# Latent keys and values in three passes over high and low parts

### What does this kernel compute?

```python
def mixer_keys_values(pkv, kv_a_g, w_ukv):
    B, L, _ = pkv.shape
    kv_lat, k_rope, na_k, na_v = jnp.split(
        pkv, [KV_LORA, KV_LORA + MLA_ROPE, KV_LORA + MLA_ROPE + NA_HEADS * NA_DIM], axis=-1)
    kv = (rmsnorm(kv_lat, kv_a_g) @ w_ukv).reshape(B, L, MLA_HEADS, MLA_NOPE + MLA_V)
    k_nope, v_mla = jnp.split(kv, [MLA_NOPE], axis=-1)
    return (k_nope, k_rope, v_mla,
            na_k.reshape(B, L, NA_HEADS, NA_DIM), na_v.reshape(B, L, NA_HEADS, NA_DIM))
```

### What was edited?

The normed latent `kvlat` is split into `kv_hi` (in the second half of `h2_lo`) and `kv_lo` (in `hT_lo`), and the two halves of `w_ukv`, keys (part 0) and values (part 1), into a quarter each of `w_hi` and `w_lo`. ScalarE makes the high part of the latent ahead of its copy of `nav` 2, that of the key weights after `nav` 3 and ahead of its copy of `ur` 0, and that of the value weights after it. VectorE makes the low part of the latent behind its copy of `nav` 3, that of the key weights behind `ur` 1 and that of the value weights behind `rotq`. TensorE's keys and values run in three passes of two matmuls, six a product in place of two. Nothing else changes but the name of two semaphores.

```diff
--- before.py
+++ after.py
@@ -325,6 +325,16 @@
         attf = att[:, :, :].rearrange("p a b -> p (a b)")
         sq = attf.rearrange("p (k t) -> p k t", t=T)
         first_ones = attf[:, 0:P]
+        kv_hi = h2_lo[:, 4:8, :].rearrange("p (k a) t -> p k (a t)", k=2)
+        kv_lo = hT_lo[:, 0:2, :]
+
+        def ukv_src(part):
+
+            return ring[:, slot_of(L_UKV), 0:2048].rearrange("p (k n) -> p k n", k=2)[:, :, 512 * part:512 * (part + 1)]
+
+        def ukv_part(split, part):
+
+            return split[:, 0, part, :].rearrange("p (k n) -> p k n", k=2)
 
         ident = con[:, CON["ident"]:CON["ident"] + P]
         tri = con[:, CON["tri"]:CON["tri"] + P]
@@ -401,7 +411,7 @@
         vstep, astep = sem("vstep"), sem("astep")
         sums_copied = sem("sums_copied")
         first_sq, ctx_added, squared = sem("first_sq"), sem("ctx_added"), sem("squared")
-        ql_hi, ql_lo = sem("ql_hi"), sem("ql_lo")
+        lat_hi, lat_lo = sem("lat_hi"), sem("lat_lo")
         sumsq = sem("sumsq")
         var = sem("var")
         std = sem("std")
@@ -754,7 +764,7 @@
                 ks = slice(4 * half, 4 * half + 4)
                 for c in range(3):
                     nc.scalar.activation(chunk_part(w_hi, CHUNK1, c)[:, ks, :], chunk_src(CHUNK1, c)[:, ks, :], ACT.Copy
-                                         ).then_inc((ql_hi, chunk_hi[0])[half], 1)
+                                         ).then_inc((lat_hi, chunk_hi[0])[half], 1)
 
             def first_root(s):
                 act.wait_ge(var, NORM_STEP[0] + s + 1)
@@ -830,6 +840,15 @@
                     act.wait_ge(lat_var, 2)
                     nc.scalar.activation(rq, rq, ACT.Sqrt).then_inc(lat_std, 1)
                     nc.scalar.activation(rkv, rkv, ACT.Sqrt).then_inc(lat_std, 1)
+                if n == NAV_DONE - 2:
+                    act.wait_ge(lat_done, 5)
+                    nc.scalar.activation(kv_hi, kvlat, ACT.Copy).then_inc(lat_hi, 1)
+                if n == NAV_DONE:
+                    act.wait_ge(landed[slot_of(L_UKV)], landed_count(L_UKV))
+                    act.wait_ge(prod_ready, NAV_DONE)
+                    nc.scalar.activation(ukv_part(w_hi, 0), ukv_src(0), ACT.Copy).then_inc(lat_hi, 1)
+                if n == NAV_DONE + 1:
+                    nc.scalar.activation(ukv_part(w_hi, 1), ukv_src(1), ACT.Copy).then_inc(lat_hi, 1)
                 for c in chunks_after(CHUNK1, n):
                     act.wait_ge(prod_ready, n + 1)
                     chunk_to_hi(0, CHUNK1, c)
@@ -1180,7 +1199,7 @@
                                             start=(k == 0), stop=(k == 1))
                 last.then_inc(lat_ss, 1)
 
-            loads = {"ur": L_UQ, "kn": L_UKV, "vm": L_UKV}
+            loads = {"ur": L_UQ}
             def tile_product(stage, chunk, c, dst, x_hi, x_lo, hi_done, lo_done, passes=range(3),
                              ks=range(KD), final=2):
 
@@ -1234,7 +1253,7 @@
                     part, x = ((w_hi, hT_hi), (w_lo, hT_hi), (w_hi, hT_lo))[n]
                     for c in cs_:
                         if x is hT_hi:
-                            done = (ql_hi, chunk_hi[0])[half] if part is w_hi else (ql_lo, chunk_lo[0])[half]
+                            done = (lat_hi, chunk_hi[0])[half] if part is w_hi else (lat_lo, chunk_lo[0])[half]
                             pe.wait_ge(done, c + 1)
                         for k in range(4 * half, 4 * half + 4):
                             if part is w_hi and c == 0:
@@ -1315,16 +1334,18 @@
                     for k in range(3):
                         last = nc.tensor.matmul(dst[:, 0:T], w[:, k, at:at + P], qlat[:, k, :],
                                                 start=(k == 0), stop=(k == 2))
-                elif kind == "kn":
-                    w = ring[:, slot_of(L_UKV), 0:2048].rearrange("p (k n) -> p k n", k=2)
-                    for k in range(2):
-                        last = nc.tensor.matmul(dst[:, :], w[:, k, i * P:(i + 1) * P], kvlat[:, k, :],
-                                                start=(k == 0), stop=(k == 1))
-                elif kind == "vm":
-                    w = ring[:, slot_of(L_UKV), 0:2048].rearrange("p (k n) -> p k n", k=2)
-                    for k in range(2):
-                        last = nc.tensor.matmul(dst[:, :], kvlat[:, k, i * P:(i + 1) * P], w[:, k, 512:1024],
-                                                start=(k == 0), stop=(k == 1))
+                elif kind in ("kn", "vm"):
+                    part = int(kind == "vm")
+                    at = slice(i * P, (i + 1) * P)
+                    passes = ((w_hi, kv_hi), (w_hi, kv_lo), (w_lo, kv_hi))
+                    for m, (split, x) in enumerate(passes):
+                        if i == 0:
+                            pe.wait_ge(*((lat_hi, 5 + part), (lat_lo, 4), (lat_lo, 5 + part))[m])
+                        w = ukv_part(split, part)
+                        for k in range(2):
+                            stationary, moving = ((w[:, k, at], x[:, k, :]) if kind == "kn" else (x[:, k, at], w[:, k, :]))
+                            last = nc.tensor.matmul(dst[:, :], stationary, moving, start=(m == 0 and k == 0),
+                                                    stop=(m == 2 and k == 1))
                 elif kind == "krs":
                     pe.wait_ge(prod_d, copied(PROD, KVL_FIRST + 2)[1])
                     last = nc.tensor.matmul(dst[:, :], same, kr_parts, start=True, stop=True)
@@ -2025,9 +2046,9 @@
             def queries_to_lo(half, cs_=range(3)):
                 ks = slice(4 * half, 4 * half + 4)
                 for c in cs_:
-                    dve.wait_ge((ql_hi, chunk_hi[0])[half], c + 1)
+                    dve.wait_ge((lat_hi, chunk_hi[0])[half], c + 1)
                     low_part(chunk_part(w_lo, CHUNK1, c)[:, ks, :], chunk_src(CHUNK1, c)[:, ks, :],
-                             chunk_part(w_hi, CHUNK1, c)[:, ks, :]).then_inc((ql_lo, chunk_lo[0])[half], 1)
+                             chunk_part(w_hi, CHUNK1, c)[:, ks, :]).then_inc((lat_lo, chunk_lo[0])[half], 1)
 
             def first_var(s):
                 at = slice(s * T, (s + 1) * T)
@@ -2166,6 +2187,13 @@
                     chunk_to_lo(0, CHUNK1, c)
                 if e == "D":
                     out_of_psum(n)
+                if n == NAV_DONE - 1:
+                    dve.wait_ge(lat_hi, 4)
+                    low_part(kv_lo, kvlat, kv_hi).then_inc(lat_lo, 1)
+                if PROD[n][:2] in (("ur", 1), ("rotq", 0)):
+                    part = int(kind == "rotq")
+                    dve.wait_ge(lat_hi, 5 + part)
+                    low_part(ukv_part(w_lo, part), ukv_src(part), ukv_part(w_hi, part)).then_inc(lat_lo, 1)
 
 
             A = ATT[0]
```

### Where does the old version spend its time?

How to read it: one execution, slowest core, us unless ns; L and a number is a source line. 1 busy time by engine, 2 the same in 40 slices (tenths; PEclk the granted TensorE clock), 3 DMA queues, 4 the chain that set the end, 5 groups by cost and what they waited for, 6 DMA issues and landing times.

```text
span 764.4 us, 11513 instructions
## 1 busy us (share of the span) xinstructions
PE 738.8 (97%) x4546; PEld 519.1 (68%) x4550; DVE 408.4 (53%) x735; ACT 309.5 (40%) x555; POOL 30.1 (4%) x42
## 2 busy tenths in 40 slices
PE   8999999999998999999999999999999999999997
PEld 3597786454696344443454346877889999999885
DVE  1594704568756122211221137877768888888443
ACT  3463202555725002001110136665656666666333
POOL 0000020033000000000000000030000000000000
PEclk9999999999999999999999999999999999999999
DMA  9973123889689899999999997305305455495101
GB/s 374 397 326 118 22 88 111 291 325 377 274 336 386 316 431 426 426 412 428 427 430 420 420 427 301 111 1 214 145 1 192 157 202 204 141 422 208 69 0 56
DMA packets 19675, 199.00 MB, mean 260 GB/s; under 512 B 2192, under 2 KB 2704, under 8 KB 4016
## 3 DMA queue, kind: packets, MB, share of 16 engines
q1 hardware_dynamic: 18720, 194.82, 63.6%
q0 software_dynamic: 624, 3.28, 1.1%
q10 hardware_dynamic: 288, 0.30, 0.1%
HBM read 197.34 MB, written 1.05 MB: 260 GB/s over the span
## 4 chain that ended last, share of the span: by engine, by line
PE 79%; DMA 9%; DVE 5%; ACT 4%; issue 1%; POOL 1%; SPq 0%; ACTq 0%; DVEq 0%; POOLq 0%
PE banks L1645 12%; PE banks L1959 8%; PE banks L1195 7%; PE banks L1682 6%; DMA ring<-in_w_up 5%; PE banks L1921 5%; PE banks L1919 5%; PE banks L1915 5%; PE banks L1406 2%; PE banks L1600 2%; DMA ring<-in_w_mod 2%; PE banks L1153 2%; PE banks L1443 2%; DVE w_lo L2008 2%; PE banks L1444 2%; PE banks L1445 2%
## 5 line engine op out<-in xcount | busy, mean ns | idle before, releaser
L2008 DVE TENSOR_TENSOR w_lo<-ring,w_hi 128x1024 fp32r<-128x1024 f32 (+1 forms) x122 | 145.8, 1203 | 75.9 <-ACT w_hi L1069 25.3
L1645 PE MATMUL banks<-ring,att 128*64 128x512 f32 x448 | 113.3, 593 | 2.7 <-DMA ring<-in_w_up 2.7
L1645 PEld LDWEIGHTS banks<-ring,att 128*64 128x64 f32 x448 | 39.4, 137 | 58.0 <-issue 49.9
L769 ACT ACTIVATE w_hi<-ring 128x1024 fp32r<-128x1024 f32 x50 | 52.1, 1056 | 37.8 <-PE banks L1195 22.9
L2403 DVE TENSOR_TENSOR front<-front,banks 128x512 f32<-128x512 f32 x8 | 5.5, 688 | 95.4 <-PE banks L1645 95.4
L1064 ACT ACTIVATE w_hi<-ring 128x1024 fp32r<-128x1024 f32 x44 | 46.1, 1055 | 15.9 <-PE banks L1921 8.1
L1915 PE MATMUL banks<-h_hi,w_hi 128*128 128x256 f32 x320 | 44.9, 283 | 0.0
L1919 PE MATMUL banks<-h_hi,w_lo 128*128 128x256 f32 x320 | 44.9, 283 | 0.0
L1921 PE MATMUL banks<-h_lo,w_hi 128*128 128x256 f32 x320 | 44.9, 283 | 0.0
L1915 PEld LDWEIGHTS banks<-h_hi,w_hi 128*128 128x128 f32 x320 | 41.3, 192 | 0.0
L1919 PEld LDWEIGHTS banks<-h_hi,w_lo 128*128 128x128 f32 x320 | 41.3, 192 | 0.0
(11 more groups left out here) (381 smaller groups left out, 1479.7 us busy)
## 6 DMA issues: line engine op xcount, KB each, us to landing
ring<-in_w_up SPq DMA_DIRECT2D x21, 2048.0 KB, 9.8
ring<-in_w_mod SPq DMA_DIRECT2D x11, 2048.0 KB, 9.2
ring<-in_w_down SPq DMA_DIRECT2D x9, 2048.0 KB, 12.8
ring<-in_w_in SPq DMA_DIRECT2D x8, 2048.0 KB, 18.6
ring<-in_w_gate SPq DMA_DIRECT2D x8, 2048.0 KB, 14.7
ring<-in_w_up SPq DMA_DIRECT2D x12, 1024.0 KB, 7.8
ring<-in_w_down SPq DMA_DIRECT2D x9, 1024.0 KB, 13.2
big<-in_w_down SPq DMA_DIRECT2D x8, 1024.0 KB, 14.2
```

What stands on the lines that cost most here:

```text
L769: nc.scalar.activation(chunk_part(w_hi, chunk, c), chunk_src(chunk, c), ACT.Copy).then_inc(chunk_hi[stage], 1)
L1645: last = nc.tensor.matmul(bank[2 + j][CAP * e:CAP * (e + 1), :], xs[:, k, at:at + CAP], gate_or_up(n + e, k, odd), start=(k == (4 if turne ...
L2008: return V.tensor_tensor(dst, src, high.bitcast(F32), ALU.subtract)
```

### What were the times without the change?

| | before |
|---|---|
| time, median of 3 runs | 765.88 us |
| profiled execution: its own time | 766.22 us |
| its span in the trace | 764.4 us |
| PE busy (share of span) | 738.8 us (97%) |
| PEld busy | 519.1 us (68%) |
| DVE busy | 408.4 us (53%) |
| ACT busy | 309.5 us (40%) |
| granted TensorE clock, mean | 0.998 of full speed |
| chain that ended last | PE 79%, DMA 9%, DVE 5%, ACT 4% |
| L769, ACT, split copy 128x1024 into `w_hi`, mean | 1056 ns |
| L2008, DVE, low part of 128x1024 into `w_lo`, mean | 1203 ns |
| L1915, PEld, weight load 128x128, mean | 192 ns |

### What was expected?

The prediction took TensorE to set the end where the change acts, with nothing added entering the chain of waits. Keys and values fall from 13.74 to about 10.94 us: 765.9 - 2.8 = 763.1 us, range 762.3 to 764.9.

### Faster or slower?

Run time stayed within half a per cent, down by 0.40%.

| | before | after |
|---|---|---|
| time, median of 6 runs each on the same chip | 765.85 us (764.57 to 766.37) | 762.74 us (761.91 to 763.16) |
| ratio, 95% interval | | 0.9960 (0.9948 to 0.9973) |
| profiled execution: own time, span | 766.22, 764.4 us | 762.98, 761.2 us |
| PE busy | 738.8 us | 735.7 us |
| DVE busy, ACT busy | 408.4, 309.5 us | 412.1, 312.0 us |

The change makes the kernel 3.1 us faster (by the interval, between 2.1 and 4.0 us).

The account below looks back on a forecast made before the run.

Parts of the forecast that it names:

- The price of the passes: Keys and values: 48 fp32r matmuls at 228 ns each, so 13.74 becomes about 10.94 us, 2.8 us less.
- the six added operations: Copies of 1.06 us each, subtractions of 1.20 us each; four of six fit 113.6 to 122.5 us; none enters the chain.
- what follows hangs on the last value product: Its end frees the weights' slot for the next load, attention follows on TensorE; both start 2.8 us earlier.
- the later waits move along unchanged: The 12.23 us wait for the output weights, beginning at 181.28 us, should move with loads and attention, 2.8 us earlier.
- The way to the other side: After 136.3 us, two later expert loads landing 2.5 us late each: 768.1 us; slower by over 0.2%, chance 0.05.

### Why was the prediction right, and where one step was not?

The main cause is the shorter work of TensorE on the path that sets the end. Sixteen plain float32 matmuls became 48 fp32r matmuls of the same size, and the stretch of keys and values fell from 13.74 to 10.93 us. 2.8 us were forecast for the whole kernel, 763.1 us; the medians differ by 3.1 us, at 762.74 us, and the interval of that difference, 2.1 to 4.0 us, holds the 2.8.

- **The price of the passes** was taken from another place in the kernel, where 48 such matmuls stood in 10.94 us. It held to 0.01 us. That it is the number of matmuls that counts was shown by leaving out a pass (7.30 us, kernel 759.4 us) and by adding one (14.55 us, kernel 766.6 us): from two passes to four, a pass costs 3.63 us on TensorE and 3.6 us of the whole time. A plain float32 matmul took 13.74 / 16 = 859 ns and an fp32r one 228 ns, a ratio of 3.8. The Trainium skill, page "FP8 and Floating Point Precision", section "TensorE Precision Notes", says that true float32 is four passes through the array, high and low parts each by each. The trace agrees nearly, but counting passes alone would give 13.74 x 3 / 4 = 10.3 us, an estimate 0.6 us under what was measured. The kernel with four passes by hand shows the same surcharge: 14.55 against 13.73 us, 6% over the plain form, and 1.1 us slower as a kernel.
- **That the six added operations (three copies on ScalarE, three subtractions on VectorE) cost nothing** held. With the parts made and waited for, but the products in plain float32, the kernel took 765.51 us against 765.53 us before. The last part, the low part of the value weights, was forecast ready near 125.4 us and was at 125.47; VectorE's copy of a key tile behind it was forecast to end near 126.8, and ended at 126.84. From 113.6 to 122.5 us VectorE rose from 4.36 to 6.55 us of 8.9 and ScalarE from 1.90 to 3.89, and TensorE did not wait for either: from the start of the earlier stretch of 48 matmuls to the start of the keys it took 43.01 us before and after the change, and it was busy for 42.86 us of that both times.
- **That what follows hangs on the last value product** held for TensorE and not for the transfers. The prediction counted on both attention and the next load, the one that takes over the slot of the key and value weights, starting 2.8 us earlier. They did, but the load did not need to. In the changed kernel it landed at 141.2 us and was first read at 150.91, so it had 9.7 us to spare. With that load alone held back from 133.6 to 137.5 us, later even than the 136.3 of before, and TensorE's stretch as short as in the changed kernel, it landed at 146.2 and was read at 151.36, and the kernel took 762.83 us. The DMA engines' share of 0.90 over attention is a mean and does not show such room. In the changed kernel the share is 1.00 from 137 to 147 us and 0.69 from 157 to 167; with the load held back, the second of these windows is at 0.79.
- **That the later waits move along unchanged** held but for one. The longest waits for expert weights in the two profiled executions are 22.55 and 22.50 us, 3.2 us apart in start. The wait for the output weights was 12.23 us before and 11.70 after, the 0.5 us by which those two executions differ beyond TensorE's share. Over all the profiled executions it was 12.04 to 12.28 us where that wait began after 181 us, 11.60 and 11.70 where it began near 179, and 10.68 where it began at 175.35. Why it is shorter when it begins earlier is open: no run changed that alone. The runs of one kernel scatter by 1.0 to 2 us, so from the medians neither this 0.5 us nor the 0.3 us between forecast and result is shown to be an effect.
- **The way to the other side**, two loads of expert weights that meet other transfers and land 2.5 us late each, did not happen. The two long waits for expert weights were 18.25 and 22.55 us before, and 18.0 to 18.4 and 22.2 to 22.5 us in the changed kernel and its four variants.

### What carries over to other kernels?

Take the price of a rewritten stretch from the same instruction form elsewhere in the same trace, not from a count of passes: three fp32r passes cost 0.80 of the plain float32 matmuls here, not 0.75, and four cost 1.06. This split paid because its parts were made in idle time of the other engines, ahead of their readers, in a stretch where TensorE waits for nothing; list for each part when it is ready and when its reader starts. Do the same for loads. A DMA share near 0.9 over a long stretch does not show what slack is in it: compare when a load lands with when it is first read, look at windows of 10 us, or hold one load back and see whether the time moves.

### What did the runs show of the hardware that was not expected?

A single fp32r matmul of 128x128 by 512 with its own weight load took 228 ns in a row of such matmuls (granted clock 1.00), while a quarter of a plain float32 matmul of that size took 859 / 4 = 215 ns. The surcharge of 13 ns showed with 32, 48 and 64 matmuls alike (7.30, 10.93 and 14.55 us). The runs do not tell where it comes from. In the row of 48 the weight loads took 188 ns each, and none of them shows as a wait of TensorE. Having a weight load every 228 ns is not enough to explain it: just ahead of the keys, 12 records of plain float32 matmuls over 256 columns (two records a matmul, so the same quarter of 859 ns), each with its own weight load of 190 ns, took 2.59 us, or 216 ns a record.
